# Load queues, the share-out of the splits, and the first and last gather slots in a hybrid attention / DeltaNet / PEER block on Trainium2

## The chip, the cores and the metric

One Trainium2 chip, all 8 of its cores. Each core computes 128 of the 1024 tokens and prepares for itself whatever those need of the earlier ones. No core waits for another, so the program's time is that of the slowest core. The metric is device time in microseconds (us).

## The reference

One layer of a block on x (1 x 1024 x 1024, float32), cut to what matters here:

```python
for l in range(DEPTH):                       # DEPTH = 1
    h = rmsnorm(x, g_mix[l])
    proj = jnp.einsum('bsd,dc->bsc', h, w_in[l])
    cq, ckv, kidx, widx, bq, bk, bv, bz, ba, bb = split_columns(proj, COL_WIDTHS)
    o_a = dsa_attention(...)                 # indexer, top 256 keys, latent attention
    o_b = gated_deltanet(...)
    x = x + jnp.einsum('bsc,cd->bsd', jnp.concatenate([o_a, o_b], axis=-1), w_out[l])
    x = x + memory_cross_attention(rmsnorm(x, g_cross[l]), rmsnorm(mem, g_mem[l]), ...)
    x = x + peer_ffn(rmsnorm(x, g_ffn[l]), w_pq[l], sub_keys[l], u_emb[l], v_emb[l])
return rmsnorm(x, g_final)
# peer_ffn, per token and each of 8 heads: top 16 of 128 x 128 experts (eidx), then
#   act = gelu(u_emb[eidx] . h);  y += sum_k softmax(best)[k] * act[k] * v_emb[eidx[k]]
```

## The kernel before

The program runs in stages, each closed by a barrier of all engines: `inputs`, `prepare`, `project_delta`, `mixers`, `cross_attention`, `experts`. The change touches the first and the last.

**`inputs`** (L123 to L465). Ten tiles of 128 tokens are taken in turn: the core's own tile, seven more of x, two of the memory. Of each comes a transposed copy (`turned`, 512 KB, three buffers) and a plain one (`rows`, 512 KB, two buffers, used only for the sum of squares). VectorE multiplies the transposed tile by the gain (`gained`, L432), ScalarE rounds it to its high half (`high`, L348), VectorE takes the difference (`low`, L437). TensorE multiplies each x tile by the latent weight in three groups of eight matmuls, high by high, low by high, high by low (`latents`, L270, L273, L277). The weight itself comes in two halves and is split the same way (`lat_split`, L339, L441). ScalarE squares the plain tile (`squares`, L335), GpSimd turns the sum into an inverse root (`invert`, L223, L225), and ScalarE takes the latents out of PSUM with it (`latents_out`, L354, L364). Seven further weight pieces of 1 MB go through two buffers (`load_piece`, L219), the second of which is the latent weight's own memory. Their high halves are made by GpSimd for pieces 0 to 3 (`piece_high`, L231) and by ScalarE for 4 to 6 (L344), their low halves by VectorE (`piece_low`, L445). Pieces 2 to 6 but one multiply the memory tiles, so TensorE starts piece 2 only when both memory tiles are split (L293, `lowed` at N).

Every engine works through a list written out by hand, and stands at the first entry that is not ready. The queue of SyncE alternates the two kinds of tile, and each load waits for its buffer, so that a transposed tile can stand behind a plain one:

```python
            load_turned(0)
            load_turned(1)
            for n in range(N):
                load_rows(n)              # waits for squared(n - 2)
                if n + 2 < N:
                    load_turned(n + 2)    # waits for lowed(n - 1)
```

GpSimd's queue holds the loads of the latent weight and of the pieces, the inverse roots and four of the splits.

**`experts`** (L1829 to L2056). For 128 slots (8 heads of 16) GpSimd gathers 128 rows of 8 KB each, by the numbers in `expert` (L1896), into nine buffers. VectorE takes the dot product of the first half (L2039), ScalarE the GELU (L1949), the weight (L1953) and a diagonal matrix of it (L1958), and TensorE multiplies that into the row's second half and sums over all slots in PSUM (L1922). The number of a head's experts comes from VectorE (`hit`, L2021, one instruction each, then one cast, L2025). For the very first slot there is a short way (L1994). GpSimd waits on `expert_ready` for slot 0, for slot 1, and then for each group of eight. After slot 127 VectorE adds the sum to x in two halves (L2044), ScalarE squares them (L1963), GpSimd makes the last inverse root, and the output is stored.

## Time and profile before

| what | value |
|---|---|
| median of 3 runs | 884.39 us (883.5 to 885.09) |
| the profiled execution, its own time | 881.94 us |
| its span, on core 3, the slowest | 880.2 us |
| spans of the 8 cores | 868.8 to 880.2 us |
| mean granted TensorE clock of core 3 | 0.928 |
| TensorE busy | 694.9 us (79%) |
| VectorE busy | 488.4 us (55%) |
| ScalarE busy | 363.3 us (41%) |
| GpSimd busy | 273.8 us (31%) |
| moved by DMA | 186.22 MB, 142.94 MB of it gathers |
| `inputs`, from the start to the first matmul of the next stage | 99.5 us |
| `experts`, from its first matmul to the end | 455.5 to 880.2 us |

A share of busy time is a mean over stages with different limits, so the table says only how large the stages are. What sets a stage's length is read from its own stretch of the trace: which engine stands idle there, and what it waits for.

### The profile page before, as it was taken

What the parts mean: (1) busy time and instruction counts of PE and PEld (TensorE: products, weight loads), DVE (VectorE), ACT (ScalarE), POOL (GpSimd) and SP (SyncE); (2) the same over time, 40 slices, a digit from 0 to 9 for tenths busy, and PEclk for the clock granted to TensorE, in tenths of its full rate; (3) what the DMA queues carried; (4) which work ended last, traced back from release to release, by engine and by line L of the source; (5) the groups of instructions that cost most, each with busy time, mean ns of one, the idle gap of its engine ahead of it and who ended that gap; (6) DMA issues with size and microseconds to landing.
All of it is one profiled execution on the core that took longest, in us unless ns stands there. A gap on an engine that the chain in (4) does not pass through costs nothing. (4 is left out here: it accounts for less than half of the span.)

```text
span 880.2 us, 11137 instructions; the slowest of 8 cores (868.8 to 880.2 us)
## 1 busy us (share of the span) xinstructions
PE 694.9 (79%) x3904; PEld 434.1 (49%) x3904; DVE 488.4 (55%) x1301; ACT 363.3 (41%) x895; POOL 273.8 (31%) x288
## 2 busy tenths in 40 slices
PE   3869889999978889988983686878686786868665
PEld 3869636878856467764652233343333333333221
DVE  4563463777747955561228727565562937456334
ACT  3564574768753334441112323424242423325223
POOL 2543001334208654410004342415152342314410
PEclk9988999999979989999996798989899898989999
DMA  8877332121001221133936999999999999999994
GB/s 233 260 241 188 109 84 74 49 72 28 22 12 42 50 73 50 49 121 114 295 166 223 336 345 341 329 335 345 339 332 337 343 340 331 339 344 342 331 334 168
DMA packets 48424, 186.22 MB, mean 212 GB/s; under 512 B 5192, under 2 KB 21744, under 8 KB 30832
## 3 DMA queue, kind: packets, MB, share of 16 engines
q0 software_dynamic: 20624, 142.94, 48.4%
q1 hardware_dynamic: 27600, 42.31, 16.0%
q8 instruction: 31, 0.51, 0.2%
q10 hardware_dynamic: 144, 0.26, 0.1%
q14 instruction: 25, 0.20, 0.1%
HBM read 183.63 MB, written 0.54 MB: 209 GB/s over the span
## 5 line engine op out<-in xcount | busy, mean ns | idle before, releaser
L1922 PE MATMUL ex_ps<-ex_rows,ex_diag 128*128 128x512 f32 x512 | 264.7, 668 | 105.1 <-ACT ex_diag L1958 99.2
L1922 PEld LDWEIGHTS ex_ps<-ex_rows,ex_diag 128*128 128x128 f32 x512 | 103.1, 211 | 261.8 <-ACT ex_diag L1958 145.0
L2039 DVE SCALAR_TENSOR_TENSOR ex_junk<-ex_rows,ex_hrow 128x1024 f32<-128x1024 f32 x128 | 153.0, 1223 | 114.6 <-DMA ex_rows<-in_uv_emb,ex_expert 113.9
L1896 POOL DMA_INDIRECT ex_rows<-in_uv_emb,ex_expert x128 | 134.9, 1054 | 256.9 <-PE ex_ps L1922 240.3
L1949 ACT ACTIVATE ex_act<-ex_dot 128x1 f32<-128x1 f32 x128 | 25.5, 199 | 138.8 <-DVE ex_junk L2039 138.0
L1958 ACT ACTIVATE ex_diag<-c_ident,ex_weight 128x128 f32<-128x128 f32 x128 | 51.4, 402 | 64.1 <-PE ex_ps L1922 61.6
L663 PE MATMUL pj_psn<-mixT,pj_wch 128*128 128x512 f32 (+1 forms) x160 | 59.4, 379 | 1.6 <-DVE pj_conv L805 1.6
L664 PE MATMUL pj_psn<-mixL,pj_wch 128*128 128x512 f32 (+1 forms) x160 | 58.3, 372 | 0.0
L805 DVE SCALAR_TENSOR_TENSOR pj_conv<-pj_psn,pj_cw,pj_conv 128x512 f32<-128x512 f32 (+4 forms) x60 | 40.2, 670 | 7.5 <-ACT pj_conv L709 5.8
L1982 DVE MAX8 ex_top<-ex_sc 128x8 f32<-128x128 f32 x32 | 7.8, 285 | 58.8 <-ACT ex_sc L1940 58.6
L1953 ACT ACTIVATE ex_weight<-ex_act,ex_gate 128x1 f32<-128x1 f32 x128 | 37.7, 295 | 4.6
L632 POOL TENSOR_TENSOR pj_wcl<-wc,pj_wch 128x1024 fp32r<-128x1024 f32 x9 | 21.6, 2403 | 51.1 <-ACT pj_wch L683 51.1
L668 PE MATMUL pj_psn<-mixT,pj_wcl 128*128 128x512 f32 (+1 forms) x160 | 36.8, 372 | 0.0
L506 ACT ACTIVATE pj_junk<-score,found 128x1024 f32<-128x1024 f32 x29 | 33.6, 1158 | 3.1 <-DVE found L523 3.1
L663 PEld LDWEIGHTS pj_psn<-mixT,pj_wch 128*128 128x128 f32 x160 | 30.0, 188 | 7.4 <-issue 2.0
L1909 PEld LDWEIGHTS ex_q<-own_hT,w_pq 128*128 128x128 f32 x256 | 30.9, 198 | 4.9 <-issue 4.9
L664 PEld LDWEIGHTS pj_psn<-mixL,pj_wch 128*128 128x128 f32 x160 | 30.1, 188 | 5.8 <-issue 0.2
L1909 PE MATMUL ex_q<-own_hT,w_pq 128*128 128x128 f32 x256 | 31.1, 281 | 0.8 <-PEq L77 0.8
L668 PEld LDWEIGHTS pj_psn<-mixT,pj_wcl 128*128 128x128 f32 x160 | 28.0, 188 | 5.9
L2021 DVE SCALAR_TENSOR_TENSOR ex_hit<-c_iota,ex_posf,ex_number 128x80 f32<-128x80 f32 x128 | 29.9, 298 | 0.6
L270 PE MATMUL in_psl<-in_lat_high,mixT 128*128 128x336 f32 x64 | 12.8, 344 | 16.0 <-ACT mixT L348 14.6
L709 ACT ACTIVATE pj_conv<-pj_psn,pj_cw 128x512 f32<-128x512 f32 (+1 forms) x20 | 12.5, 623 | 25.6 <-DVE pj_psn L783 23.3
(376 smaller groups left out, 1179.7 us busy)
## 6 DMA issues: line engine op xcount, KB each, us to landing
w_pq<-in_w_pq SPq DMA_DIRECT2D x8, 1024.0 KB, 28.0
wc<-in_w_in SPq DMA_DIRECT2D x12, 512.0 KB, 3.9
in_turned<-in_x_turned SPq DMA_DIRECT2D x8, 512.0 KB, 6.2
nat<-in_w_out SPq DMA_DIRECT2D x8, 512.0 KB, 3.7
in_rows<-in_x SPq DMA_DIRECT2D x4, 512.0 KB
scales<-in_x SPq DMA_DIRECT2D x4, 512.0 KB
in_lat_weight<-in_w_in POOLq DMA_DIRECT2D x2, 1024.0 KB, 10.8
in_weight<-in_wv_x POOLq DMA_DIRECT2D x2, 1024.0 KB, 7.2
```

The source lines that it names most:

```text
L506: act.activation(junk, score, ACT.Sign, bias=col.f(GUESS), accum_out=col.f(COUNT)).then_inc(s["counted"], 1)
L663: pe.matmul(out, lhsT=wch[:, c % 2, k, :], rhs=hT[:, k, cols], start=(k == 0), stop=False)
L664: pe.matmul(out, lhsT=wch[:, c % 2, k, :], rhs=hL[:, k, cols], start=False, stop=False)
L668: last = pe.matmul(out, lhsT=wcl[:, c % 2, k, :], rhs=hT[:, k, cols], start=False, stop=(k == DK - 1))
L805: ins = dve.scalar_tensor_tensor(out, src, cw[:, place[c], tap:tap + 1], out, ALU.mult, ALU.add)
L1896: pool.indirect_dma_start(rows[:, n % NB, :], None, a["uv_emb"], bass.IndirectOffsetOnAxis(ap=expert[:, n // K, n % K:n % K + 1], axis=0)) ...
L1909: last = pe.matmul(psq[:, h % 2, i * P:(i + 1) * P], lhsT=w_pq[:, k, (2 * h + i) * P:(2 * h + i + 1) * P], rhs=hT[:, k, :], start=(k == 0) ...
L1922: last = pe.matmul(psY[:, half, :], lhsT=diag[:, n % 2, :], rhs=half_of(rows[:, n % NB, D_MODEL:], half), start=(n == 0), stop=(n == SLOTS ...
L1953: act.activation(weight[:, at], act_[:, at], ACT.Copy, scale=gate[:, n // K, n % K:n % K + 1]).then_inc(s["weighed"], 1)
L1958: act.activation(diag[:, n % 2, :], ident, ACT.Copy, scale=weight[:, at]).then_inc(s["diag_ready"], 1)
L2021: last = dve.scalar_tensor_tensor(hit[:, k, :], iota[:, 0:NC], posf[:, k:k + 1], number[:, :], ALU.is_equal, ALU.mult, accum_out=chosen[:, ...
L2039: dve.scalar_tensor_tensor(junk[:, n % 2, :], rows[:, n % NB, 0:D_MODEL], 1.0, hrow[:, :], ALU.mult, ALU.mult, accum_out=dot[:, n:n + 1]). ...
```

## The change

In `inputs` each load queue gets one consumer. SyncE's queue keeps the transposed tiles and takes the latent weight; the plain tiles are issued by ScalarE between its own instructions; GpSimd's queue keeps the pieces, the first of them behind both halves of `lat_high`. GpSimd makes no split any more: pieces 0 to 3 are split by ScalarE as 4 to 6 were. In the lists of ScalarE and VectorE `high(9)` goes ahead of `squares(7)`, `gained(2)` and `gained(3)` ahead of `low(1)` and `low(2)`, `gained(9)` ahead of `low(8)`. In `experts` the first group of head 0 leaves out the `hit` of slot 0, casts slots 1 and 2 after two `hit`s and slots 3 to 7 after five more. Slot 127 gets no diagonal and no matmul: VectorE multiplies its row by its weight and adds it to x.

```diff
@@ -199,11 +184,10 @@
 
             sp.dma_start(gain[:, :, :], a["g_in"]).then_inc(s["gain_loaded"], 16)
             load_turned(0)
-            load_turned(1)
-            for n in range(N):
-                load_rows(n)
-                if n + 2 < N:
-                    load_turned(n + 2)
+            for i in range(2):
+                sp.dma_start(lat_weight[:, half_k(i), :], a["w_lat"][:, half_k(i), :]).then_inc(s[f"lat_loaded{i}"], 16)
+            for n in range(1, N):
+                load_turned(n)
...
-            def piece_high(j):
-                pool.wait_ge(s[f"piece_loaded{j % NW}"], 16 * (j // NW + 1))
-                if j >= NW:
-                    pool.wait_ge(s["mm"], job_of["piece", j - NW] + 1)
-                pool.tensor_copy(high_[:, j % NW], weight[j % NW]).then_inc(s["piece_high"], 1)
-
-            for i in range(2):
-                pool.dma_start(lat_weight[:, half_k(i), :], a["w_lat"][:, half_k(i), :]).then_inc(s[f"lat_loaded{i}"], 16)
             pool.memset(power[:, :], -0.5).then_inc(s["power_ready"], 1)
             pool.wait_ge(s["power_ready"], 1)
-            invert(0)
+            pool.wait_ge(s["lat_high"], 2)
             load_piece(0)
-            invert(1)
             load_piece(1)
-            piece_high(0)
-            invert(2)
-            invert(3)
+            for n in range(4):
+                invert(n)
             load_piece(2)
-            piece_high(1)
             invert(4)
-            piece_high(2)
             invert(5)
             load_piece(3)
             invert(6)
-            piece_high(3)
             invert(7)
             load_piece(4)
...
+            def load_rows(n):
+                kind, t = tiles[n]
+                if n >= NR:
+                    act.wait_ge(s["squared"], n - NR + 1)
+                act.dma_start(rows[n % NR][:, :], a[kind][toks(t), :]).then_inc(s[f"rows_loaded{n % NR}"], 16)
...
             def piece_high(j):
                 act.wait_ge(s[f"piece_loaded{j % NW}"], 16 * (j // NW + 1))
-                act.wait_ge(s["mm"], job_of["piece", j - NW] + 1)
-                act.activation(high_[:, j % NW], weight[j % NW], ACT.Copy).then_inc(s["piece_high_late"], 1)
+                if j >= NW:
+                    act.wait_ge(s["mm"], job_of["piece", j - NW] + 1)
+                act.activation(high_[:, j % NW], weight[j % NW], ACT.Copy).then_inc(s["piece_high"], 1)
...
             lat_split(0)
             high(0)
             lat_split(1)
+            load_rows(0)
+            load_rows(1)
             high(1)
             squares(0)
             high(2)
             latents_out(0)
+            load_rows(2)
             squares(1)
             high(3)
+            piece_high(0)
+            load_rows(3)
             latents_out(1)
             squares(2)
             high(4)
+            load_rows(4)
             latents_out(2)
             squares(3)
             high(5)
+            piece_high(1)
+            load_rows(5)
             latents_out(3)
             squares(4)
             high(6)
+            load_rows(6)
             piece_out(0)
             latents_out(4)
             squares(5)
             high(7)
+            load_rows(7)
+            piece_high(2)
             latents_out(5)
             squares(6)
             high(8)
+            load_rows(8)
+            high(9)
             squares(7)
-            high(9)
+            load_rows(9)
+            piece_high(3)
             piece_out(1)
             latents_out(6)
             squares(8)
...
             lat_split(1)
+            gained(2)
             low(1)
-            gained(2)
+            gained(3)
             low(2)
-            gained(3)
             low(3)
             piece_low(0)
...
             gained(8)
+            gained(9)
             low(8)
-            gained(9)
             low(9)
...
+    FIRST = (0, 1, 3)
...
-                if n == 0:
-                    pool.wait_ge(s["expert_ready"], 1)
-                elif n == 1 or n % W == 0:
-                    pool.wait_ge(s["expert_ready"], n // W + 2)
+                if n in FIRST:
+                    pool.wait_ge(s["expert_ready"], FIRST.index(n) + 1)
+                elif n % W == 0:
+                    pool.wait_ge(s["expert_ready"], n // W + len(FIRST))
...
             def slot(n):
+                if n == SLOTS - 1:
+                    return
                 pe.wait_ge(s["diag_ready"], n + 1)
                 for half in range(2):
-                    last = pe.matmul(psY[:, half, :], lhsT=diag[:, n % 2, :], rhs=half_of(rows[:, n % NB, D_MODEL:], half), start=(n == 0), stop=(n == SLOTS - 1))
-                    if n == SLOTS - 1:
+                    last = pe.matmul(psY[:, half, :], lhsT=diag[:, n % 2, :], rhs=half_of(rows[:, n % NB, D_MODEL:], half), start=(n == 0), stop=(n == SLOTS - 2))
+                    if n == SLOTS - 2:
                         last.then_inc(s["y_half"], 1)
-                if n < SLOTS - 1:
+                if n < SLOTS - 2:
                     last.then_inc(s["y_mm"], 1)
...
                 act.activation(weight[:, at], act_[:, at], ACT.Copy, scale=gate[:, n // K, n % K:n % K + 1]).then_inc(s["weighed"], 1)
+                if n == SLOTS - 1:
+                    return
...
-                    for k in range(W * r, W * r + W):
+                    for k in range(1 if h == r == 0 else W * r, W * r + W):
                         last = dve.scalar_tensor_tensor(hit[:, k, :], iota[:, 0:NC], posf[:, k:k + 1], number[:, :], ALU.is_equal, ALU.mult, accum_out=chosen[:, k:k + 1])
+                        if h == r == 0 and k + 1 in FIRST:
+                            order.then(last)
+                            ready = slice(FIRST[FIRST.index(k + 1) - 1], k + 1)
+                            dve.tensor_copy(expert[:, 0, ready], chosen[:, ready]).then_inc(s["expert_ready"], 1)
                     order.then(last)
 
-                    ready = slice(1, W) if h == r == 0 else part
+                    ready = slice(FIRST[-1], W) if h == r == 0 else part
                     dve.tensor_copy(expert[:, h, ready], chosen[:, ready]).then_inc(s["expert_ready"], 1)
-                    dve.wait_ge(s["expert_ready"], 2 * h + r + 2)
+                    dve.wait_ge(s["expert_ready"], 2 * h + r + len(FIRST))
...
                 dve.wait_ge(s["y_half"], half + 1)
-                dve.tensor_tensor(half_of(x, half), half_of(x, half), psY[:, half, :], ALU.add).then_inc(s["y_added"], 1)
+                order.then(dve.tensor_tensor(half_of(x, half), half_of(x, half), psY[:, half, :], ALU.add))
+
+                dve.wait_ge(s["weighed"], SLOTS)
+                dve.scalar_tensor_tensor(half_of(x, half), half_of(rows[:, (SLOTS - 1) % NB, D_MODEL:], half), weight[:, SLOTS - 1:SLOTS], half_of(x, half), ALU.mult, ALU.add).then_inc(s["y_added"], 1)
```

What the lists look like now, at the three places that the prediction speaks of. First GpSimd's queue in `inputs`, from its first load to the second inverse root, as it was (`in_rinv` is the inverse root, `in_weight` and `in_lat_weight` the two piece buffers, `in_w_lat` the latent weight in memory):

```order
L234 DMA in_lat_weight<-in_w_lat 128x1344 x2
L235 MEMSET in_power 128x1
L223 ISA
L223 TENSOR_SCALAR in_rinv<-in_rss 128x1
L225 TENSOR_TENSOR in_rinv<-in_rinv,in_power 128x1
L219 DMA in_weight<-in_w_in 128x8x256
L223 TENSOR_SCALAR in_rinv<-in_rss 128x1
L225 TENSOR_TENSOR in_rinv<-in_rinv,in_power 128x1
L219 DMA in_lat_weight<-in_w_in 128x8x256
L231 CAST in_high<-in_weight 128x2048
```

and as it is now:

```order
L211 MEMSET in_power 128x1
L203 DMA in_weight<-in_w_in 128x8x256
L203 DMA in_lat_weight<-in_w_in 128x8x256
L207 ISA
L207 TENSOR_SCALAR in_rinv<-in_rss 128x1
L209 TENSOR_TENSOR in_rinv<-in_rinv,in_power 128x1
L207 TENSOR_SCALAR in_rinv<-in_rss 128x1
```

The two loads of the latent weight and the splits have left the queue, and the first two piece loads stand ahead of every inverse root.

Next ScalarE's queue in `inputs`, from the second tile's `high` to the fourth's, before:

```order
L348 ACTIVATE mixT<-in_turned 128x8x128
L335 ACTIVATE in_rows,in_rss<-in_rows 128x1024
L348 ACTIVATE mixT<-in_turned 128x8x128
L354 ACTIVATE in_tok_junk,lat_ssq<-in_psl,in_rinv 128x256
L354 ACTIVATE in_tok_junk,lat_ssq<-in_psl,in_rinv 128x64
L364 ACTIVATE lat<-in_psl,in_rinv 128x336
L335 ACTIVATE scales,in_rss<-scales 128x1024
L348 ACTIVATE mixT<-in_turned 128x8x128
L354 ACTIVATE in_tok_junk,lat_ssq<-in_psl,in_rinv 128x256
L354 ACTIVATE in_tok_junk,lat_ssq<-in_psl,in_rinv 128x64
```

and now, from the loads ahead of the second tile's `high` to the split of piece 0 behind the fourth's (`in_rows` and `scales` are the two buffers of plain tiles):

```order
L308 DMA in_rows<-in_x 128x1024
L308 DMA scales<-in_x 128x1024
L326 ACTIVATE mixT<-in_turned 128x8x128
L312 ACTIVATE in_rows,in_rss<-in_rows 128x1024
L326 ACTIVATE mixT<-in_turned 128x8x128
L332 ACTIVATE in_tok_junk,lat_ssq<-in_psl,in_rinv 128x256
L332 ACTIVATE in_tok_junk,lat_ssq<-in_psl,in_rinv 128x64
L342 ACTIVATE lat<-in_psl,in_rinv 128x336
L308 DMA in_rows<-in_x 128x1024
L312 ACTIVATE scales,in_rss<-scales 128x1024
L326 ACTIVATE mixT<-in_turned 128x8x128
L322 ACTIVATE in_high<-in_weight 128x2048
```

Loads of plain tiles and the split of a piece have come between the instructions that stood there.

Last VectorE's queue in `experts`, head 0, where the numbers of the first eight experts are made, before:

```order
L2018 MATCH_REPLACE ex_cand<-ex_best,ex_cand 128x80
L2019 CAST ex_posf<-ex_pos 128x8
L2021 SCALAR_TENSOR_TENSOR ex_hit,ex_chosen<-c_iota,ex_posf,ex_number 128x80 x8
L2025 CAST ex_expert<-ex_chosen 128x7
L2010 MAX ex_best<-ex_cand 128x8
```

and now:

```order
L2016 MATCH_REPLACE ex_cand<-ex_best,ex_cand 128x80
L2017 CAST ex_posf<-ex_pos 128x8
L2019 SCALAR_TENSOR_TENSOR ex_hit,ex_chosen<-c_iota,ex_posf,ex_number 128x80 x2
L2023 CAST ex_expert<-ex_chosen 128x2
L2019 SCALAR_TENSOR_TENSOR ex_hit,ex_chosen<-c_iota,ex_posf,ex_number 128x80 x5
L2027 CAST ex_expert<-ex_chosen 128x5
L2008 MAX ex_best<-ex_cand 128x8
```

One `hit` has gone, and one cast of two numbers stands after the second one.

## Rows read from the trace of the kernel before

**Rows 1.** Windows of core 3: length; busy (x count) per engine; PEclk; DMA share; GB/s.

```profile
3.00:57.00 54.00, 38.45 (x240) 36.93 (x240) 32.80 (x22) 25.05 (x53) 23.53 (x19) 1.00 0.87 259
64.60:98.60 34.00, 33.14 (x240) 31.46 (x240) 10.46 (x6) 15.84 (x27) 8.90 (x10) 0.91 0.50 138
466.00:868.00 402.00, 288.77 (x724) 129.41 (x724) 227.77 (x789) 138.78 (x425) 133.76 (x127) 0.89 0.98 334
470.00:472.00 2.00, 0.00 (x0) 0.00 (x0) 1.39 (x13) 0.54 (x3) 1.73 (x2) 0.50 0.34 78
```

**Rows 2.** Timeline: start us, us, engine line op out<-in xcount [idle before <-releaser]; TensorE.

```profile
19.68 1.39 PE L277 MATMUL in_psl<-in_lat_low,mixT 128*128 128x336 f32 x8
...
64.61 2.05 PE L297 MATMUL in_psl<-in_memH,in_high 128*128 128x256 f32 x8 [8.21 <-DVE in_memL L437]
...
99.48 0.80 PE L980 MATMUL sp_ps<-c_relhot,rel_bias_sb 32*8 32x384 f32 x2 [0.92 <-PEq L77]
```

**Rows 3.** Timeline, the first weights and tiles, ScalarE and VectorE.

```profile
11.18 1.32 ACT L339 ACTIVATE in_lat_high<-in_lat_weight 128x1344 fp32r<-128x1344 f32 x1 [9.16 <-DMA in_lat_weight<-in_w_lat]
11.36 1.23 DVE L432 TENSOR_TENSOR in_turned<-in_turned,in_gain 128x1024 f32<-128x1024 f32 x1 [3.46 <-DMA in_turned<-in_x_turned]
...
16.37 1.56 DVE L441 TENSOR_TENSOR in_lat_low<-in_lat_weight,in_lat_high 128x1344 fp32r<-128x1344 f32 x1 [0.19 <-ACT in_lat_high L339]
```

**Rows 4.** Timeline, piece 0: its load and what waits for it.

```profile
20.58 0.99 POOL L219 DMA_DIRECT2D in_weight<-in_w_in  x1
...
31.58 2.29 DVE L445 TENSOR_TENSOR in_low<-in_weight,in_high 128x2048 fp32r<-128x2048 f32 x1 [5.54 <-POOL in_high L231]
...
33.79 1.22 DVE L432 TENSOR_TENSOR in_turned<-in_turned,in_gain 128x1024 f32<-128x1024 f32 x1
```

**Rows 5.** Timeline, 39 to 64 us: splits of GpSimd beside VectorE, the memory tiles.

```profile
39.62 3.67 DVE L437 TENSOR_TENSOR mixL<-in_turned,mixT 128x1024 fp32r<-128x1024 f32 x1 [1.13 <-ACT mixT L348]
...
40.29 1.90 POOL L231 CAST in_high<-in_lat_weight 128x2048 fp32r<-128x2048 f32 x1
...
53.75 2.48 POOL L225 TENSOR_TENSOR in_rinv<-in_rinv,in_power 128x1 f32<-128x1 f32 x1
...
56.31 0.47 ACT L354 ACTIVATE in_tok_junk<-in_psl,in_rinv 128x256 f32<-128x256 f32 x1 [4.46 <-issue]
...
59.75 1.23 DVE L437 TENSOR_TENSOR in_memL<-in_turned,in_memH 128x1024 fp32r<-128x1024 f32 x1 [2.80 <-ACT in_memH L348]
...
63.24 1.23 DVE L437 TENSOR_TENSOR in_memL<-in_turned,in_memH 128x1024 fp32r<-128x1024 f32 x1 [1.12 <-ACT in_memH L348]
```

**Rows 6.** L198 and L344: duration ns min/median/max; landing of a 512 KB load.

```profile
L198 SPq DMA_DIRECT2D in_turned<-in_x_turned x8: 327/426/617, 1.2 to 38.9; - x8
...
DMA to landing us min/median/max: 5.6/6.2/9.7
...
L344 ACT ACTIVATE in_high<-in_weight x2: 1913/1915/1917, 77.8 to 88.5; 128x2048 fp32r<-128x2048 f32 x2
```

**Rows 7.** Timeline, `experts`: second and last hit, cast, gather of slot 1.

```profile
466.63 0.30 DVE L2021 SCALAR_TENSOR_TENSOR ex_hit<-c_iota,ex_posf,ex_number 128x80 f32<-128x80 f32 x1
...
467.97 0.30 DVE L2021 SCALAR_TENSOR_TENSOR ex_hit<-c_iota,ex_posf,ex_number 128x80 f32<-128x80 f32 x1
...
468.31 0.17 DVE L2025 CAST ex_expert<-ex_chosen 128x7 uint32<-128x7 f32 x1
...
468.75 0.95 POOL L1896 DMA_INDIRECT ex_rows<-in_uv_emb,ex_expert  x1 [3.52 <-DVE ex_expert L2025]
```

**Rows 8.** Timeline, the end: slot 126 on TensorE, slot 127 on ScalarE, adds.

```profile
868.48 1.98 PE L1922 MATMUL ex_ps<-ex_rows,ex_diag 128*128 128x512 f32 x4 [0.49 <-ACT ex_diag L1958]
...
870.16 0.29 ACT L1953 ACTIVATE ex_weight<-ex_act,ex_gate 128x1 f32<-128x1 f32 x1
...
872.11 0.69 DVE L2044 TENSOR_TENSOR stream<-stream,ex_ps 128x512 f32<-128x512 f32 x1 [2.21 <-PE ex_ps L1922]
...
872.97 0.69 DVE L2044 TENSOR_TENSOR stream<-stream,ex_ps 128x512 f32<-128x512 f32 x1 [0.17 <-PE ex_ps L1922]
```

More of the change, by code:

```diff
@@ L161, in inputs @@
         psm = ctx.enter_context(nc.psum_tensor("in_psm", [P, 512], F32))
-        s = ctx.enter_context(phase(nc, "inputs", "gain_loaded ident_loaded rest_loaded eps_ready power_ready squared meaned inverted x_spread mem_spread mem_scales gained high lowed tok_squared mm evac k_evac lat_loaded0 lat_loaded1 lat_high lat_low piece_high piece_high_late piece_low "
+        s = ctx.enter_context(phase(nc, "inputs", "gain_loaded ident_loaded rest_loaded eps_ready power_ready squared meaned inverted x_spread mem_spread mem_scales gained high lowed tok_squared mm evac k_evac lat_loaded0 lat_loaded1 lat_high lat_low piece_high piece_low "
             + " ".join(f"rows_loaded{i}" for i in range(NR)) + " " + " ".join(f"turned_loaded{i}" for i in range(NX)) + " " + " ".join(f"piece_loaded{i}" for i in range(NW))))
@@ L168, in inputs @@
         is_k = [kind == "piece" and pieces[which][0] == "k" for kind, which in jobs]
-        LATE = 4
-        def wait_high(eng, j):
-            if j < LATE:
-                eng.wait_ge(s["piece_high"], j + 1)
-            else:
-                eng.wait_ge(s["piece_high_late"], j - LATE + 1)
         def wait_evac(eng, i):
@@ L187, in _ @@
         def _(sp):
-            def load_rows(n):
-                kind, t = tiles[n]
-                if n >= NR:
-                    sp.wait_ge(s["squared"], n - NR + 1)
-                sp.dma_start(rows[n % NR][:, :], a[kind][toks(t), :]).then_inc(s[f"rows_loaded{n % NR}"], 16)
             def load_turned(n):
@@ L290, in piece @@
                     (lhs_high, lhs_low), (rhs_high, rhs_low) = map(own, (hT, hL)), map(whole_, (high, low))
-                wait_high(pe, j)
+                pe.wait_ge(s["piece_high"], j + 1)
                 if kind in "kv":
@@ L443, in piece_low @@
             def piece_low(j):
-                wait_high(dve, j)
+                dve.wait_ge(s["piece_high"], j + 1)
                 dve.tensor_tensor(low_[:, j % NW], weight[j % NW], high_[:, j % NW].bitcast(F32), ALU.subtract).then_inc(s["piece_low"], 1)
@@ L1941, in route @@
                 yield
-                act.wait_ge(s["expert_ready"], 2 * (h + 1) + 1)
+                act.wait_ge(s["expert_ready"], 2 * h + 1 + len(FIRST))
                 act.activation(gate[:, h, :], best[:, :], ACT.Exp, bias=nbest[:, :], scale=rinv_x, accum_out=gsum[:, h:h + 1]).then_inc(s["exp_done"], 1)
```

## The prediction

> **What bounds the kernel now.** I read three views, from coarse to fine. First the stages by windows [rows 1]. Over most of `experts` the DMA engines are busy for 0.98 of the time at 334 GB/s while every compute engine has room: there the gathers set the pace, and the end moves only if the first gathers start earlier or the work behind the last one is shorter. In `inputs` they are busy for 0.87 at 259 GB/s, and no compute engine is full either: a mixture of loads and waits. Second, TensorE's idle time in `inputs` [rows 2]. From 19.68 us it works nearly without a break, until it stands still for 8.21 us, for the second memory tile's low half. From 64.61 to the first matmul of the next stage at 99.48 are 34.9 us, and TensorE is busy in nearly all of it (33.14 of the 34.00 us to 98.60 [rows 1]). So the stage is as long as the time of this milestone, M, when the memory tiles are split: 63.24 + 1.23 = 64.5 us [rows 5], and then a fixed tail of 34.9. Third, what held M back [rows 3 to 5]. All stages are closed by barriers, so what `inputs` gains reaches the end.
>
> **Part 1, the start.** Now ScalarE gets the first half of the latent weight at 11.18 us and VectorE finishes its second low half at 16.37 + 1.56 = 17.9 [rows 3]. In the new order the two halves (1.38 MB) are right behind the first tile on one queue, so ScalarE starts some 2 to 3 us earlier; but the second tile is now behind both, and VectorE takes its gain first. Take it 1.6 us later than 11.36, then four VectorE instructions (1.2 + 1.2 + 1.5 + 1.6 = 5.5 us by the rows) end at 18.5, within 0.6 us of before. TensorE, whose third group began at 19.68 because its first ones came late, begins it at about 18.1. That is 1.5 us, but it lands in the idle time ahead of M, so I count it at nothing. It does let everything behind run closer to the loads.
>
> **Part 2, piece 0.** Its load is issued at 20.58, after an inverse root, and VectorE stands 5.54 us for its high half, so that the gain of the fifth tile begins at 33.79 [rows 4]. The load now waits for the second weight half on ScalarE only, about 12.5 us, and is in before it is asked for, around 25 us. The two gains taken ahead of a low half fill two waits of 1.1 us of the kind in [rows 5]; of these 2.2, part 1's loss of 0.6 and some caution leave 0.9. The fifth gain begins at 33.79 - 5.54 - 0.9 = 27.4. **M comes 6.4 us earlier** by this alone.
>
> **Part 3, between there and M.** VectorE's 3.67 us instruction beside GpSimd's split took 3.67 - 1.23 = 2.4 too long; ScalarE stood 4.46 us for an inverse root that itself stretched to 2.48 behind a split, and for that the first memory tile's low half waited 2.80 instead of 1.12, 1.7 more [rows 5]. With one 1.1 saved by the memory tiles' two gains in a row this is 5.2 us. The chain alone would thus put M at 64.5 - 6.4 - 5.2 = 52.9.
>
> The rows show VectorE held although its instruction began 0.67 us ahead of GpSimd's split [rows 5]. The Trainium skill (SBUF — State Buffer, Who interferes with whom) has the port pair of the two as an exclusive lock in which whoever issues first keeps it and the other waits in full. By that rule GpSimd would have been the one to wait, removing the split would give VectorE nothing at this place, and the chain's M would be 55.3 instead of 52.9. I take the row, since VectorE's length is measured there.
>
> **What is put in its place on ScalarE.** Three splits of 1.92 us ahead of M, and nine issues of 0.33 to 0.62 us, nearest rows SyncE's own [rows 6]: 5.8 + 3.8 = 9.6 us. ScalarE is busy 25.05 of 54.0 us to 57 [rows 1]; with the last tiles and these it has some 38 us of work in the 44 between 9 and 53. It fits, as long as ScalarE does not stand. Below: no cost at all, as it is idle half the time; above: all 9.6 us on the chain. The fourth split and the tail's work lie beside TensorE's 34.9 us.
>
> **What the loads allow.** Ahead of M must have landed: the weight 1.38 MB, ten transposed tiles 5.24, seven plain ones 3.67, three pieces 3.15, in all 13.4 MB; one more plain tile and a fourth piece are in flight and take their share, 15.0 MB. At the 259 GB/s that `inputs` reached [rows 1], from 3 us on, that is 55 to 61 us. This is later than the 52.9 of the chain, so the loads will bound M. I take 58.5, nearer the upper end, because a load that nobody waits for yet takes its share from one that somebody does. **M moves by 6.0 us, from 64.5 to 58.5**, with 52.9 and 61 as ends. TensorE's idle time ahead of M stays about 7 us, so I leave the tail as it is, its half-speed start included (2.05 us for eight matmuls [rows 2]). The constants, issued earlier, are few bytes.
>
> **Part 4, the first gathers.** The cast of slots 1 to 7 starts 0.34 us after the last `hit` starts, and the gather 0.44 after the cast [rows 7]. With slot 0's `hit` gone, the second `hit` to run (466.63) ends the new group: cast at 466.97, gather of slot 1 at 467.41 instead of 468.75, 1.3 us earlier, and its followers with it, as each takes 1.2 us on GpSimd and the third group is cast by about 468.4. Between 470 and 472 the DMA engines are busy for 0.34 only [rows 1], 1.3 us idle, so all of it is fillable: **-1.3**, at worst 0, if the stage's rate is set elsewhere.
>
> **Part 5, the last slot.** TensorE's matmuls of slot 126 end at 868.48 + 1.98 = 870.5; VectorE is free 2.21 us ahead of 872.11, at 869.9; the weight of slot 127 is there at 870.16 + 0.29 = 870.45 [rows 8]. Now VectorE does four halves of about 0.69 (two adds of the kind in the rows; the multiply-adds are taken as dear) from 869.95, with 0.05 for each order wait: 872.8, against 872.97 + 0.69 = 873.66. **-0.85**, at worst 0. Diagonal and matmuls are gone and nobody waits for them.
>
> **The sum.** -6.0 - 1.3 - 0.85 = -8.15, rounded to -8.0. The profiled execution, 881.94 us, stands 2.45 below the median of the three runs, 884.39; I move the median: **876.4 us**. A measurement of this kernel can tell about 0.2%, 1.8 us, from no change.
>
> **The rivals.**
> - *The loads eat it.* What `inputs` needs is bandwidth, which three queues do not have more of than two: at 0.87 busy there is little left, and if the rate falls to 235 GB/s with three queues open, 15.0 MB are in at 67 us and 13.4 at 60; M stays near 64. Only parts 4 and 5 remain: 884.4 - 2.15 = 882.2. For it speaks the 0.87, against it that 0.13 of 54 us are 7 us of empty engines. The Trainium skill (DMA: Bandwidth & Descriptors, Issuing engines are not separate DMA queues) says that loads from the three issuing engines share the same 16 DMA engines and save only issue time. By this rule the new share-out gives no bandwidth; that it reorders loads is what is left.
> - *The chain holds.* If the freed order lets the loads run at the 334 GB/s of the gathers [rows 1], 15.0 MB need 45 us, and M is at the chain's 52.9: 884.4 - 11.6 - 2.15 = 870.6.
> - *Slower: plain tiles late on ScalarE.* Each `squares(n)` now stands in the queue that issued its load. ScalarE's 25.05 us to 57 hold about six and a half tiles [rows 1], 3.4 each after the two weight splits; between issue and use lie a tile and a half and an issue, 5.5 us. A load of that size lands after 5.6 us at least, 6.2 in the median, 9.7 at most [rows 6]. Everything behind it stands too, the next `high` and with it VectorE and TensorE. Seven such stalls lie ahead of M. At the median they cost 5 us, within my forecast; at 9.7 they cost 29 on top of the chain, M at 82, 884.4 + 17.8 - 2.15 = 900.0. It ends slower by over 0.2% once the mean landing passes 5.5 + (11.6 + 2.15 + 1.8)/7 = 7.7 us. Three queues at once make long landings likelier than two did; against it stands the median.
> - *Parts 4 and 5 give nothing*, the gathers' end being set by the chip's memory: 884.4 - 6.0 = 878.4.
>
> **How the numbers follow.** Forecast 0.60, loads 0.16, chain 0.12, late plain tiles 0.06, gathers nothing 0.06. Faster: all of the forecast, the chain and the last, and 0.10 of the loads' 0.16: 0.88. The other 0.06 of the loads is no change, the late tiles 0.06 are slower. The range leaves out most of the chain's case below and the late tiles above: 872.5 to 882.4.
>
> **What would show it.** VectorE's 5.54 us for piece 0 gone, no split on GpSimd, no VectorE instruction of 1024 over 2 us; TensorE's wait ahead of piece 2 ending near 58.5 and the next stage's first matmul near 93.5; DMA share to M over 0.9; gather 1 within 0.9 us of the first cast's start; 2.8 us or less from the last dot product to the second sum. It is wrong if ScalarE waits on plain tiles for more than 1 us each, if M stays above 62, or if `experts` does not shorten by 2 us from its first matmul.

## The result, and the profile after

The changed kernel takes 879.96 us in the median of six runs (878.96 to 906.88), the kernel before 884.75 on the same chip (883.5 to 888.27). The ratio is 0.9937 with a 95% interval of 0.9921 to 0.9953, about 5.6 us less, where 8.0 were forecast. That is faster, as forecast, and inside the range, but 3.6 us above the forecast 876.4. In some executions the cores of one die show a lower granted clock and a longer span; all ratios here leave those out, and as all three executions with only the splits moved were such, no time of that kernel is given. The profiled execution took 878.96 us; its slowest core is 7, with a span of 877.2; core 3, which the prediction read, has 872.1.

First the stages, by windows of the changed kernel (length; busy and count for TensorE's matmuls, its weight loads, VectorE, ScalarE, GpSimd; granted clock, DMA share, GB/s), for core 3 and core 7:

```profile
core 3: us, PE busy (x) PEld busy (x) DVE busy (x) ACT busy (x) POOL busy (x), PEclk, DMA share, GB/s
3.00:57.00 54.00, 39.77 (x240) 38.34 (x240) 32.58 (x25) 35.10 (x63) 12.59 (x18) 0.97 0.93 281
...
466.00:868.00 402.00, 286.43 (x728) 127.76 (x728) 229.84 (x765) 141.49 (x433) 128.62 (x128) 0.91 0.97 332
469.00:471.00 2.00, 0.03 (x1) 0.00 (x0) 1.77 (x11) 1.67 (x2) 1.61 (x2) 0.50 1.02 324
...
core 7: us, PE busy (x) PEld busy (x) DVE busy (x) ACT busy (x) POOL busy (x), PEclk, DMA share, GB/s
3.00:57.00 54.00, 41.27 (x240) 39.63 (x240) 33.06 (x25) 35.49 (x64) 13.34 (x18) 0.92 0.94 284
```

Against [rows 1] the DMA share to 57 us rose from 0.87 to 0.93 and the rate from 259 to 281 GB/s: more is in flight at once, as loads stand less behind waits that are not theirs (piece 0's is issued at 13.76 us, in the next view, for 20.58 [rows 4]). The gathers' rate, 332, is what it was.

Next the timeline of `inputs` on core 3 of the changed kernel, to the first matmul of the next stage (start, duration, engine, line, operation, and in brackets the idle time before and its releaser):

```profile
13.76 1.13 POOL L203 DMA_DIRECT2D in_weight<-in_w_in  x1 [12.93 <-ACT in_lat_high L316]
...
17.64 1.06 ACT L312 ACTIVATE in_rows<-in_rows 128x1024 f32<-128x1024 f32 x1 [2.26 <-DMA in_rows<-in_x]
...
17.89 2.19 PE L248 MATMUL in_psl<-in_lat_low,mixT 128*128 128x336 f32 x8
...
24.73 1.23 DVE L424 TENSOR_TENSOR in_turned<-in_turned,in_gain 128x1024 f32<-128x1024 f32 x1 [4.09 <-DMA in_turned<-in_x_turned]
...
28.88 2.29 DVE L437 TENSOR_TENSOR in_low<-in_weight,in_high 128x2048 fp32r<-128x2048 f32 x1 [0.58 <-ACT in_high L322]
...
31.09 1.22 DVE L424 TENSOR_TENSOR in_turned<-in_turned,in_gain 128x1024 f32<-128x1024 f32 x1
...
55.47 2.36 DVE L429 TENSOR_TENSOR in_memL<-in_turned,in_memH 128x1024 fp32r<-128x1024 f32 x2
...
57.98 2.04 PE L268 MATMUL in_psl<-in_memH,in_high 128*128 128x256 f32 x8 [3.59 <-DVE in_memL L429]
...
93.27 0.80 PE L972 MATMUL sp_ps<-c_relhot,rel_bias_sb 32*8 32x384 f32 x2 [0.93 <-PEq L77]
```

From here on M is read as the start of TensorE's first matmul of piece 2, 0.15 us behind the end of the last low half. It is 57.98 instead of 64.61 [rows 2]. VectorE's 5.54 us for piece 0 [rows 4] are down to 0.58, but it now stands 4.09 for the fourth transposed tile, so the fifth gain begins at 31.09 and not at 27.4. From M to the next stage are 35.3 us, 0.4 more than before: on this core the forecast of 93.5 holds. On the slowest core it does not. Core 7, the same view from M on:

```profile
57.17 0.34 ACTq L308 DMA_DIRECT2D scales<-in_mem  x1
...
57.51 1.23 PE L268 MATMUL in_psl<-in_memH,in_high 128*128 128x256 f32 x8 [1.64 <-DVE in_memL L429]
...
62.42 1.12 PE L276 MATMUL in_psl<-in_memL,in_high 128*128 128x256 f32 x8
...
66.27 1.06 ACT L312 ACTIVATE scales<-scales 128x1024 f32<-128x1024 f32 x1 [2.04 <-DMA scales<-in_mem]
...
67.78 0.54 POOL L209 TENSOR_TENSOR in_rinv<-in_rinv,in_power 128x1 f32<-128x1 f32 x1
...
68.46 1.19 PE L233 MATMUL in_psm<-c_ident,in_rinv 128*128 128x128 f32 x4 [4.93 <-POOL in_rinv L209]
69.45 2.77 PE L233 MATMUL in_psb<-c_ident,in_rinv 128*128 128x128 f32 x12
...
96.60 0.80 PE L972 MATMUL sp_ps<-c_relhot,rel_bias_sb 32*8 32x384 f32 x2 [0.93 <-PEq L77]
```

Read it upwards. Behind piece 2 TensorE spreads the ten inverse roots over the partitions (`spread`), and for that it needs the tenth. Here it waits 4.93 us, the matmuls after the wait run at half speed (four take 1.19 us where they took 0.60), and M + 39.1 us is the next stage. The root waits for the square of the last plain tile, and ScalarE stands for that tile's load: issued at 57.17, landed at 66.27, 9.1 us for 512 KB. Core 3 has the same wait with 1.39 us; before, no core had one.

What else was sent ahead of that load stands in SyncE's own queue, core 7 of the changed kernel:

```profile
45.76 0.33 SPq L183 DMA_DIRECT2D in_turned<-in_mem_turned  x1
46.13 0.43 SPq L191 DMA_DIRECT2D c_ident<-in_c_ident  x1
46.61 0.43 SPq L193 DMA_DIRECT2D c_flip<-in_c_flip  x1
...
53.63 0.65 SPq L193 DMA_DIRECT2D stream<-in_x  x1
54.32 0.43 SPq L193 DMA_DIRECT2D rel_bias_sb<-in_rel_bias  x1
```

and in the timeline of the kernel before, core 3, with the last plain tile's square and the spread:

```profile
60.78 0.33 SPq L192 DMA_DIRECT2D scales<-in_mem  x1
61.15 0.45 SPq L207 DMA_DIRECT2D c_ident<-in_c_ident  x1
...
67.15 0.43 SPq L209 DMA_DIRECT2D stream<-in_x  x1
...
67.94 1.06 ACT L335 ACTIVATE scales<-scales 128x1024 f32<-128x1024 f32 x1 [0.59 <-DMA scales<-in_mem]
...
73.06 0.60 PE L262 MATMUL in_psm<-c_ident,in_rinv 128*128 128x128 f32 x4
```

The fourteen constants stood behind the last plain tile before; now all of them, 512 KB of `stream` included, are issued ahead of it. Before, the last square began 5.1 us ahead of the spread; on core 7 it is now 2.2 us. On core 3 the last plain tile is under way from 57.64 to about 65.8 us. From 57.64 to 66 the DMA engines spent 31% of their time on SyncE's queue, which by then holds nothing but constants and moves 0.61 MB, 34% on the plain tiles (1.01 MB) and 30% on the pieces (0.94 MB). So the constants cost more time than their bytes let expect.

In `experts`, core 3 of the changed kernel, the second `hit`, cast, gathers of slots 1 and 2, and the last slot:

```profile
462.20 0.30 DVE L2019 SCALAR_TENSOR_TENSOR ex_hit<-c_iota,ex_posf,ex_number 128x80 f32<-128x80 f32 x1
...
462.54 0.17 DVE L2023 CAST ex_expert<-ex_chosen 128x2 uint32<-128x2 f32 x1
...
462.98 0.99 POOL L1890 DMA_INDIRECT ex_rows<-in_uv_emb,ex_expert  x1 [2.17 <-DVE ex_expert L2023]
...
464.24 0.94 POOL L1890 DMA_INDIRECT ex_rows<-in_uv_emb,ex_expert  x1 [0.27 <-issue]
...
861.54 1.22 DVE L2041 SCALAR_TENSOR_TENSOR ex_junk<-ex_rows,ex_hrow 128x1024 f32<-128x1024 f32 x1 [1.22 <-DMA ex_rows<-in_uv_emb,ex_expert]
...
862.69 0.68 DVE L2046 TENSOR_TENSOR stream<-stream,ex_ps 128x512 f32<-128x512 f32 x1
...
863.45 0.75 DVE L2049 SCALAR_TENSOR_TENSOR stream<-ex_rows,ex_weight,stream 128x512 f32<-128x512 f32 x1
...
864.84 0.75 DVE L2049 SCALAR_TENSOR_TENSOR stream<-ex_rows,ex_weight,stream 128x512 f32<-128x512 f32 x1
```

Both parts came as written: the gather of slot 1 is 0.44 us behind its cast, and 2.8 us lie between the end of the last dot product and that of the second sum.

### The profile page after: what moved, and what is told of

It reads as the page before. It is cut to its first block and busy times, and to the rows that moved or that the text cites. A ratio compares the mean times of both kernels' runs of the same rounds, so it can differ in the third digit from the quotient of the medians.

```text
span 877.2 us, 11130 instructions; the slowest of 8 cores (867.3 to 877.2 us)
## 1 busy us (share of the span) xinstructions
PE 692.8 (79%) x3900; PEld 434.7 (50%) x3900; DVE 487.2 (56%) x1302; ACT 370.9 (42%) x898; POOL 256.7 (29%) x282
## 5 line engine op out<-in xcount | busy, mean ns | idle before, releaser
L1918 PE MATMUL ex_ps<-ex_rows,ex_diag 128*128 128x512 f32 x508 | 257.4, 655 | 108.6 <-ACT ex_diag L1956 108.6
L1918 PEld LDWEIGHTS ex_ps<-ex_rows,ex_diag 128*128 128x128 f32 x508 | 100.4, 208 | 260.5 <-ACT ex_diag L1956 155.0
L498 ACT ACTIVATE pj_junk<-score,found 128x1024 f32<-128x1024 f32 x29 | 33.6, 1157 | 3.1 <-DVE found L515 3.1
```

Of the source, the lines that this page charges most:

```text
L498: act.activation(junk, score, ACT.Sign, bias=col.f(GUESS), accum_out=col.f(COUNT)).then_inc(s["counted"], 1)
L1918: last = pe.matmul(psY[:, half, :], lhsT=diag[:, n % 2, :], rhs=half_of(rows[:, n % NB, D_MODEL:], half), start=(n == 0), stop=(n == SLOTS ...
```

## The experiments

One table holds the stages of all of them. Each number is the mean over the cores, worked out from TensorE's and VectorE's rows of each core (all eight, but six for the splits on ScalarE alone, and six or seven in some rows where TensorE's record of the piece is incomplete; over all eight M, wait and tail of those rows shift by at most 0.3 us): M; TensorE's wait ahead of the spread; the tail from M to the next stage's first matmul; the middle stages to the first matmul of `experts`; from there to the gather of slot 1; and from the last dot product to the second sum.

| kernel | M | wait | tail | middle | to gather 1 | last slot |
|---|---|---|---|---|---|---|
| before | 64.25 | 0.00 | 33.34 | 354.2 | 13.21 | 3.77 |
| before, again | 64.44 | 0.00 | 33.15 | 355.1 | 13.21 | 3.76 |
| the change | 57.26 | 2.72 | 36.79 | 356.9 | 11.88 | 2.81 |
| inputs only | 57.28 | 2.16 | 36.27 | 354.5 | 13.21 | 3.76 |
| experts only | 64.91 | 0.03 | 32.72 | 354.9 | 11.87 | 2.82 |
| memory rows on SyncE | 56.87 | 0.30 | 33.56 | 354.4 | 11.87 | 2.82 |
| half rows | 55.78 | 1.25 | 34.64 | 356.2 | 11.87 | 2.82 |
| splits on GpSimd | 58.48 | 1.90 | 35.68 | 355.1 | 11.87 | 2.84 |
| only splits on ScalarE | 61.82 | 0.09 | 33.24 | 354.6 | 13.21 | 3.77 |
| fill | 57.23 | 1.97 | 33.88 | 358.0 | 12.08 | 2.82 |
| squares sooner | 57.25 | 0.74 | 32.78 | 357.6 | 12.11 | 2.82 |
| late constants | 56.88 | 0.35 | 33.88 | 355.0 | 11.87 | 2.81 |
| late constants, again | 57.03 | 0.27 | 34.42 | 354.6 | 11.87 | 2.81 |
| all together | 57.13 | 0.75 | 32.99 | 355.8 | 11.87 | 2.81 |

**The kernel before once more**, unchanged, one execution.

> The kernel before, profiled a second time, as the yardstick for stage lengths averaged over the 8 cores. In its first profile the memory tiles are split at 64.3 us, the next stage starts 33.3 us later, the stages between inputs and experts take 354.2 us, experts 423.7 us. Theory A (the 2.7 us by which the middle stages were longer in the changed kernel's profile are chance of that execution): the middle stages differ here from 354.2 by as much, 1 to 3 us, although nothing is changed. Theory B (they come from the denser work in inputs): 354.2 within 0.7 us.

881.78 us. The middle stages took 355.1 us, with 352.9 to 356.9 from core to core; over all the kernels here, which leave them untouched, they lie between 354.2 and 358.0. This repeat moved by 0.9 us, between the two expectations. But the inputs part alone, with the same work in `inputs`, has 354.5, and the late constants below 355.0 and 354.6, so the 2.7 us that the middle stages have more in the change's profile do not come from the change, and I take them as chance. That is why those two spans differ by 2.9 us in the mean and the timed kernels by 5.6.

**Each half of the change alone**, the rest as before: the edits are those of the diff above, in `inputs` or in `experts`.

> Only the part of the change in inputs. Theory A (inputs gains about 3.5 us for all that follows, experts 2.2): ratio about 0.996, -3.5 us; memory tiles split near 57.3, tail near 36.8. Theory B (what inputs gains is handed back in the middle stages by a lower granted clock): ratio 0.999 to 1.000, middle stages near 357.

> Only the part of the change in experts. Theory A: -1.3 us for the gathers and -0.95 us for the last slot, ratio about 0.9975; first matmul of experts to the gather of slot 1 11.9 us instead of 13.2, last dot product to second sum 2.8 instead of 3.8. Theory B (the gathers' rate is set by the memory that the cores share, so an earlier start is lost by the end): only the last slot's 0.95 us, ratio 0.999, and the stretch from gather 1 to the last dot product 1.3 us longer.

Inputs only: ratio 0.9930 (0.9903 to 0.9956), 6.2 us. Experts only: 0.9981 (0.9962 to 1.0000), 1.7 us, at the edge of what can be measured; its two stretches are shorter by 1.34 and 0.95 us on every core, and the gathers between them take no longer (399.3 against 400.2 us). The inputs alone show M at 57.3 and the longer tail (36.3), so both come from `inputs`. Their 6.2 us are more than the 3.5 expected and more than the 4.0 by which M and tail are shorter in the table; the interval, 3.9 to 8.6 us, takes in only the second. The two halves add up to 7.9 us where both together gave 5.6, which the three intervals allow.

**The memory's plain tiles on SyncE**, ahead of the constants, which then stand behind a wait as they did before the change:

```diff
             for n in range(1, N):
                 load_turned(n)
+            for n in range(N - MT, N):
+                sp.wait_ge(s["squared"], n - NR + 1)
+                sp.dma_start(rows[n % NR][:, :], a["mem"][toks(tiles[n][1]), :]).then_inc(s[f"rows_loaded{n % NR}"], 16)
...
-            load_rows(8)
...
-            load_rows(9)
```

> The changed kernel with the two plain memory tiles issued by SyncE between its last transposed tile and the constants, instead of by ScalarE. Theory A (the tail of inputs grew by 3.5 us because the last plain tile lands late among the constants, so that the spread of the inverse roots holds TensorE up by 1.4 to 4.9 us and halves its clock): the last plain tile lands in under 6 us, TensorE's wait for GpSimd ahead of the spread is under 0.5 us, the tail is near 33.5 us and the ratio near 0.990. Theory B (the tail grew by TensorE's clock alone): the wait goes but the tail stays above 35.5, ratio 0.993 to 0.994 as for the change.

Ratio 0.9911 (0.9879 to 0.9943), 7.9 us, what had been forecast for the change without this edit. The wait falls from 2.72 to 0.30 and the tail from 36.8 to 33.6. Its core 3, timeline:

```profile
56.92 0.33 SPq L193 DMA_DIRECT2D scales<-in_mem  x1
...
57.26 2.05 PE L271 MATMUL in_psl<-in_memH,in_high 128*128 128x256 f32 x8 [3.70 <-DVE in_memL L430]
...
62.86 1.05 ACT L315 ACTIVATE scales<-scales 128x1024 f32<-128x1024 f32 x1
...
65.51 0.60 PE L236 MATMUL in_psm<-c_ident,in_rinv 128*128 128x128 f32 x4
```

The load is issued 0.7 us sooner than in the change (56.92 for 57.64), and its square starts 3.0 us sooner. That is not yet the cause, since this edit moves both the issuing engine and the constants. The next one parts them.

**Late constants**: the plain tiles stay on ScalarE, and only the constants are held back.

```diff
             sp.dma_start(*loads[0]).then_inc(s["ident_loaded"], 16)
+            sp.wait_ge(s["squared"], N)
             for dst, src in loads[1:]:
                 sp.dma_start(dst, src).then_inc(s["rest_loaded"], 16)
```

> The changed kernel, but SyncE issues the identity matrix where it did and all other constants, with the 512 KB of the stream, only when all ten tiles are squared. The plain tiles stay on ScalarE. Theory A (the constants, issued between the last transposed tile and the last plain tiles, are what makes the plain tiles of the memory land 9 us after their issue): their landing falls to 6 to 7 us, TensorE's wait ahead of the spread from 2.7 to under 1, the tail from 36.8 to 34.5 or less. Theory B (it is that ScalarE issues them late and beside pieces 3 and 4, whatever the constants do): landing stays above 8 us, the wait above 2, the tail above 36.

872.14 us in one execution. The DMA issues of 50 to 70 us on core 3, the change and then this kernel (KB each, median us to landing):

```profile
in_weight<-in_wv_x POOLq DMA_DIRECT2D x1, 1024.0 KB, 9.6
...
stream<-in_x SPq DMA_DIRECT2D x1, 512.0 KB, 7.3
scales<-in_mem ACTq DMA_DIRECT2D x1, 512.0 KB, 8.2
```

```profile
in_rows<-in_mem ACTq DMA_DIRECT2D x1, 512.0 KB, 4.3
scales<-in_mem ACTq DMA_DIRECT2D x1, 512.0 KB, 3.8
```

The last plain tile lands 3.8 us after its issue instead of 8.2 (over the cores 3.8 to 4.0 instead of 5.6 to 9.1), the wait is 0.35 and the tail 33.9. So Theory A holds, and the constants account for 2.9 of the 3.45 us by which the tail grew. The same kernel, timed over several runs:

> The kernel with the late constants once more, now timed. Theory A (the constants alone made the tail of the change longer, so that holding them back gives the forecast of the prediction): M 57, tail 33.9, experts 421.5, time against the kernel before 0.990 to 0.992, where the change had 0.9937. Theory B (its one look was lucky): ratio 0.993 or more, wait ahead of the spread above 1.

872.85 us, ratio 0.9882 (0.9856 to 0.9909), 10.4 us, more than either theory had. Its interval lies wholly below that of the change, so one added wait clearly brings more. How much is less sure: the ratios differ by 4.9 us, M and tail together by 3.3 in the first execution and 2.6 in this one.

**Half rows.** How much of M is set by bytes? This kernel leaves the second half of each plain row out of the sums of squares and does not load it, 2.6 MB less.

```diff
-                act.dma_start(rows[n % NR][:, :], a[kind][toks(t), :]).then_inc(s[f"rows_loaded{n % NR}"], 16)
+                act.dma_start(rows[n % NR][:, 0:512], a[kind][toks(t), 0:512]).then_inc(s[f"rows_loaded{n % NR}"], 16)
```

> The changed kernel, but each plain tile is loaded only in its first 512 columns; the other half of its buffers is set to zero once, and the squares run at full length, so the sums of squares leave out half of each row. Some 1.8 to 2.1 MB less must land before the memory tiles are split. Theory A (the loads bound that milestone): it falls from 57.3 us, the mean of the 8 cores, towards the chain's 53, by 4 us or more, and the DMA share up to it drops under 0.90. Theory B (the chain of ScalarE and VectorE bounds it): it stays within 1 us of 57.3.

M is 55.8, only 1.5 us earlier, between the two expectations; the DMA share to 57 us falls from 0.94 to 0.88 in the mean of the cores. Seven plain tiles lie ahead of M, so 1.8 MB were gone there, 6.4 us at 287 GB/s. The DMA engines' own busy time to 57 us fell by less, 3.6 us (0.066 of 54). Had the loads alone set M, most of at least this would show.

**Splits on GpSimd**: the change, but pieces 0 to 3 split by GpSimd in its old order; and the reverse, **only the splits on ScalarE**, the queues as before.

```diff
             load_piece(1)
-            for n in range(4):
-                invert(n)
+            invert(0)
+            invert(1)
+            piece_high(0)
+            invert(2)
+            invert(3)
             load_piece(2)
+            piece_high(1)
             invert(4)
+            piece_high(2)
             invert(5)
             load_piece(3)
             invert(6)
+            piece_high(3)
...
-            piece_high(0)
...
-            piece_high(1)
...
-            piece_high(2)
...
-            piece_high(3)
```

> The changed kernel with the splits of pieces 0 to 3 back on GpSimd, at their old places among the inverse roots; the load queues as changed. Theory A (VectorE held by GpSimd's splits, and ScalarE by inverse roots behind them, are worth 4 to 5 us): the milestone comes at 61 to 62 us, VectorE shows instructions of 1024 elements over 2 us. Theory B (all of the 7 us comes from the queues): 57 to 58 us.

> The kernel before with the splits of pieces 0 to 3 on ScalarE at the places that the change gives them, and all load queues as before. Theory A (both parts count): the milestone at 60 to 62 us, VectorE's wait for piece 0 still over 4 us. Theory B (the splits alone are the gain): 57 to 58. Theory C (without the earlier load of piece 0 ScalarE stands at its split and everything behind it waits): later than the 64.3 of before.

With the splits back on GpSimd M is 58.5, 1.2 later than the change and 5.8 earlier than before. With the splits moved and the queues left, M is 61.8, 2.4 earlier. The first kernel keeps not only the changed queues but also the reordered `gained` and `high` of the change, and the second has neither. So the queues and the new order together give most; no run parts these two. Putting the splits back costs 1.2 us, far from the 4 to 5 of Theory A. The kernel with only the splits moved still waits, here on its core 4, for piece 0, whose load is as late as ever:

```profile
31.37 2.29 DVE L437 TENSOR_TENSOR in_low<-in_weight,in_high 128x2048 fp32r<-128x2048 f32 x1 [5.01 <-ACT in_high L332]
```

and the long VectorE instruction of [rows 5] is back with the splits on GpSimd, core 3:

```profile
38.12 3.47 DVE L445 TENSOR_TENSOR mixL<-in_turned,mixT 128x1024 fp32r<-128x1024 f32 x1 [1.13 <-ACT mixT L346]
38.60 1.91 POOL L224 CAST in_high<-in_lat_weight 128x2048 fp32r<-128x2048 f32 x1
```

**Fill.** With the memory rows on SyncE, TensorE's idle time ahead of M is followed by a start below full speed on seven of eight cores (1.66 to 2.05 us for eight matmuls, 1.19 on the other; granted clock 0.50 from 57 to 62 us on core 3). On top of the memory rows on SyncE, twenty matmuls whose result is overwritten keep it busy.

```diff
             for i, (kind, which) in enumerate(jobs):
+                if i == job_of["piece", 2]:
+                    for _ in range(20):
+                        pe.matmul(psm[:, 0:N_LAT], lhsT=lat_high[:, 0, 0:P], rhs=lat_high[:, 1, :], start=True, stop=True)
```

> The kernel of e4_mem_rows with 20 matmuls of 336 columns on data that is already there, into a PSUM bank that nobody has used yet, in TensorE's idle time ahead of piece 2 (3.1 us at full speed, where TensorE stood 3.9). Theory A (the half-speed start of piece 2 costs 2 us): its first eight matmuls take 1.1 instead of 2.0 us, the tail is 31.5 instead of 33.6, the ratio 0.9885. Theory B (TensorE's denser work is paid for by a lower clock later): the tail does not shorten by 1 us, ratio 0.991.

Ratio 0.9904 (0.9872 to 0.9937), no different from 0.9911. Idle time ahead of M is 1.04 us and the granted clock from 57 to 95 us 0.99, so the half-speed start is gone; but TensorE reaches the spread earlier and waits 1.97 there. What the clock gave, it seems, the last inverse root took back. To test that, the root comes sooner:

```diff
             piece_high(3)
+            squares(8)
             piece_out(1)
+            squares(9)
             latents_out(6)
-            squares(8)
-            squares(9)
             latents_out(7)
```

> The kernel of the fill and of the memory rows on SyncE, but ScalarE does the squares of the last two plain tiles sooner: squares(8) right behind the split of piece 3 and ahead of the z piece's way out of PSUM, squares(9) right behind that. Theory A (what is left of TensorE's wait ahead of the spread, 1.97 us with the fill, is the last plain tile's place in ScalarE's list, three entries behind the z piece): its squares start at about 62.0 instead of 63.0, the wait falls to 1.0 or less, the tail from 33.9 to 32.9 or less, the time against the kernel before to 0.989. Theory B (the last plain tile's landing sets it, as its buffer is free only after squares(7) at 56.8 and a load takes 5 to 6 us): the squares start stays at 62.5 to 63, the wait at 1.7 to 2, the tail at 33.9, the time at 0.990.

872.53 us; the last square starts at 61.8 instead of 63.0, the wait is 0.74 and the tail 32.8, 4.0 us shorter than the change's. Its ratio, 0.9860 (0.9828 to 0.9893), rests on only four runs of the kernel before, so I rely on its own time. It is the wait that went, as it should if the root had held the fill's gain; the sooner squares without the fill were not run. At last everything at once:

> The kernel of the squares sooner (fill, memory rows on SyncE, squares(8) and squares(9) ahead), and all constants but the identity matrix only when all ten tiles are squared. Theory A (the constants still take DMA time from the pieces and plain tiles around 50 to 62 us): the wait ahead of the spread falls from 0.74 to under 0.3, the tail from 32.8 to 32.0 or less, the time against the kernel before to 0.985 to 0.988. Theory B (with the memory rows ahead of them in the queue the constants cost nothing more): M 57.2, wait 0.7, tail 32.8 as without it, the time the same as there within 0.1%.

873.24 us, ratio 0.9889 (0.9865 to 0.9912). Theory B holds: wait 0.75 and tail 33.0, as without the held constants, for with the memory rows ahead of them in SyncE's queue they were late already. The best kernels, 872.5 to 873.2 us, the fill's among them, can't be told apart; the plain late constants are the simplest of them.

## Why the prediction was right, and where it was wrong

**Part 1** held: TensorE's third group began at 17.89 (forecast 18.1).

**Part 2 was mis-sized.** The 5.54 us wait went, as said, but the fifth gain came 2.7 us earlier (33.79 to 31.09), not 6.4. I had the piece's load come free and not asked what else was late: the fourth transposed tile lands only at 24.7, and VectorE stands 4.09 for it. Its buffer came free with the first tile's low half, at 15.4, and it took 9.3 us to land; on core 3 the transposed tiles now need 9.1 us in the median for 6.2 before [rows 6], with more loads open at once.

**Part 3 and the loads.** M came at 57.98 on core 3 for a forecast of 58.5, and 7.0 us earlier in the mean for 6.0. The number was near by a blend, and so in part by luck, not by the one bound I named: the early tiles do wait for loads, but with 1.8 MB less ahead of M it moves 1.5 us only, and the chain is not at 52.9 either, by the 3.7 us that part 2 lost; with them it would have been at 56.6, only 1.4 us under the measured 57.98. The shares of that gain are now known: queues with the new order 5.8 alone, splits 2.4 alone, both 7.0. The 3.67 us instruction does come and go with GpSimd's cast, but part 3 priced it, what hung on it and one reordered gain at 5.2 us of M, and the splits turned out to be worth 1.2 (on top of the queues) to 2.4 (alone).

The Trainium skill (SBUF — State Buffer, Who interferes with whom) has whoever issues first keep the port pair and the other wait. By that VectorE, which in the kernel with the splits back began 0.48 us ahead of the cast, would have taken its 1.22 us; the trace has 3.47, as [rows 5] had 3.67. Here too the row decides. The Trainium skill (DMA: Bandwidth & Descriptors, Issuing engines are not separate DMA queues) says that loads share the same 16 DMA engines whoever issues them, and that several issuers save only issue time. The constants agree: SyncE sent them early, and ScalarE's tile landed in 8.2 instead of 3.8 us. The rate of the stage did rise, from 259 to 281 GB/s on core 3 (262 to 287 in the mean of the cores, 277 with the splits left on GpSimd). I put that down to fewer loads standing behind others, as the DMA share rose with it, from 0.87 to 0.93.

**The step that failed is the fixed tail.** "So I leave the tail as it is", and "the constants, issued earlier, are few bytes". The tail grew by 3.45 us in the mean and to 39.1 on core 7. About half of this, 1.76 us, lies between M and the spread; the other 1.69 lie behind it, where five of the cores did the first four matmuls of the spread at half speed after the wait (1.09 to 1.19 us, 0.60 before). Two errors lie in the step. The tail has an input of its own, the tenth inverse root. In the mean of the cores its square began 5.5 us ahead of the spread (66.7 and 72.2), and the root needs some 2.2 of these. M moved by 7.0 us, this square by 1.9 only, to 64.7, so the slack of 3.3 was used up. And the constants are 0.49 MB besides the 0.52 MB of `stream`: 1.01 MB, 3.9 us at 259 GB/s. They had been held back by the old queue's waits, and nothing held them now. With the constants held back and all else as in the change the wait is gone: 2.72 to 0.35.

**Parts 4 and 5** came at 1.33 and 0.96 us for 1.3 and 0.85. The sum is then 7.0 - 3.45 + 1.33 + 0.96 = 5.8 against 5.6 measured.

**The rivals.** The loads did not eat it. Late plain tiles on ScalarE did occur, but mildly: landings of 5.7 to 9.9 us with a median of 6.7, and three waits of 4.9 us in all on core 3. Two of them, 2.26 and 2.22 us, are over the 1 us that the prediction had named as a sign of being wrong. The mechanism was right and I put it at the wrong place: it hurt behind M, at the last tile, where I had said that all lies beside TensorE's 34.9 us.

## What to carry to other kernels

When a milestone moves earlier, list what the work behind it needs besides it, each with its own load and its own buffer; a wait of zero there says nothing of slack. When a queue loses its waits, look for what they held back: count the bytes behind them and when they will run, and keep loads that nobody wants yet behind a wait on purpose. One such line was worth some 3 us here by the stages, 4.9 by the ratios, beside 5.6 for the whole change.

## What was not expected of the hardware

On core 7 of the changed kernel eight matmuls of 336 columns take 1.55 us from about 35 to 56 us, where core 3 has 1.40 for the same at the same time:

```profile
37.33 1.55 PE L244 MATMUL in_psl<-in_lat_high,mixL 128*128 128x336 f32 x8
```

The windows of 35 to 56 us on core 7 grant it a clock of 0.81 with TensorE busy for 20.87 of 21 us:

```profile
35.00:56.00 21.00, 20.87 (x129) 20.57 (x127) 15.02 (x11) 17.36 (x33) 8.32 (x10) 0.81 0.94 277
```

That lies between the levels of 1.2 and 2.4 GHz, yet no group of matmuls in it takes twice its time; each takes a tenth more. All four cores of that die, 4 to 7, have 0.81 to 0.84 in this stretch, the other four 0.94 to 1.00. On core 7 it left less idle time ahead of M (1.64 us), and there the first eight matmuls of piece 2 took 1.23 us, where core 3, idle for 3.59, had 2.04 and stayed near 0.5 from 57.9 to 63.2 us. Core 4 had 1.23 us too, after 2.90 us of idling. Why that die shows it is open; no run aimed at it.
